# Evacuating the single heads of the seventh attention unit in whole 128-row blocks

**Profiler page.** How to read it: one execution, slowest core, us unless ns; L and a number is a source line. 1 busy time by engine, 2 the same in 40 slices (tenths; PEclk the granted TensorE clock), 3 DMA queues, 4 the chain that set the end, 5 groups by cost and what they waited for, 6 DMA issues and landing times.

```text
span 1351.3 us, 20737 instructions; the slowest of 8 cores (1347.5 to 1351.3 us)
## 1 busy us (share of the span) xinstructions
PE 1310.8 (97%) x6707; PEld 624.3 (46%) x6707; DVE 1008.0 (75%) x1640; ACT 767.1 (57%) x1289; POOL 97.6 (7%) x154
## 2 busy tenths in 40 slices
PE   3999999899999999999999999999999999999997
PEld 2555653444444444444444444444444444444445
DVE  2767657898777677677678789888787667676588
ACT  2667667898762651742768445543751742733765
POOL 3100001200000000000000000000000000000032
PEclk8999999999999999999999999999999999999999
DMA  9852428560022222222225132360132222223206
GB/s 255 181 145 70 111 56 185 168 201 1 1 48 47 48 34 45 47 48 49 51 72 143 32 61 36 54 180 1 21 54 36 48 48 48 46 34 63 48 16 250
DMA packets 28681, 103.98 MB, mean 77 GB/s; under 512 B 3888, under 2 KB 6304, under 8 KB 25376
## 3 DMA queue, kind: packets, MB, share of 16 engines
q0 software_dynamic: 16928, 58.99, 24.4%
q1 hardware_dynamic: 10960, 43.11, 9.5%
q10 hardware_dynamic: 688, 0.56, 0.1%
HBM read 131.63 MB, written 12.70 MB: 107 GB/s over the span
## 4 chain that ended last, share of the span: by engine, by line
PE 94%; DMA 3%; DVE 2%; issue 1%; ACT 1%; POOL 0%; DVEq 0%; SPq 0%; ACTq 0%; POOLq 0%
PE psum L404 94%; DMA arena<-wv 2%; DVE arena L422 1%; DMA arena<-scr 1%; DVE arena L425 1%; ACT arena L417 0%; DMA scr<-arena 0%; ACT arena L432 0%; POOL arena L438 0%; DVE arena L1131 0%; ACT arena L658 0%; DVE arena L555 0%; ACT psum L417 0%; SPq L438 0%; DVEq L366 0%
## 5 line engine op out<-in xcount | busy, mean ns | idle before, releaser
L404 PE MATMUL psum<-arena 128*128 128x512 bf16 (+6 forms) x6707 | 1310.8, 363 | 32.7 <-DMA arena<-cst 13.8
L404 PEld LDWEIGHTS psum<-arena 128*128 128x128 bf16 (+2 forms) x6707 | 624.3, 101 | 719.0 <-issue 78.3
L422 DVE TENSOR_TENSOR arena<-arena,psum 128x512 f32<-128x512 f32 (+2 forms) x328 | 226.9, 704 | 73.9 <-PE psum L404 68.1
L417 ACT ACTIVATE arena<-psum 128x512 bf16<-128x512 f32 (+3 forms) x296 | 190.8, 659 | 84.0 <-PE psum L404 73.6
L1131 DVE TENSOR_TENSOR arena<-arena 128x512 bf16<-128x512 bf16 (+1 forms) x454 | 229.1, 534 | 12.2 <-ACT arena L554 2.9
L422 DVE TENSOR_TENSOR arena<-arena 128x512 f32<-128x512 f32 (+4 forms) x215 | 181.9, 872 | 27.1 <-ACT arena L417 11.8
L417 ACT ACTIVATE psum<-psum 128x512 f32<-128x512 f32 x144 | 84.1, 584 | 202.6 <-PE psum L404 194.5
L422 DVE TENSOR_TENSOR psum<-arena,psum 128x512 f32<-128x512 f32 x144 | 100.2, 696 | 122.8 <-PE psum L404 111.4
L425 DVE SCALAR_TENSOR_TENSOR arena<-arena 128x512 bf16<-128x512 f32 (+4 forms) x210 | 157.0, 792 | 17.9 <-ACT arena L417 17.6
L432 ACT COPY arena<-psum 128x512 f32<-128x512 f32 (+1 forms) x177 | 105.1, 595 | 113.3 <-PE psum L404 109.6
L432 ACT CAST arena<-psum 128x512 bf16<-128x512 f32 (+2 forms) x132 | 81.4, 621 | 69.6 <-PE psum L404 68.4
(11 more groups left out here) (28 smaller groups left out, 114.3 us busy)
## 6 DMA issues: line engine op xcount, KB each, us to landing
arena<-wup POOLq DMA_DIRECT2D x32, 512.0 KB, 5.0
arena<-wdn POOLq DMA_DIRECT2D x32, 512.0 KB, 5.0
arena<-xT SPq DMA_DIRECT2D x8, 1024.0 KB, 24.5
arena<-arena SPq DMA_DIRECT2D x30, 256.0 KB, 3.1
arena<-scr SPq DMA_DIRECT2D x28, 256.0 KB, 4.5
arena<-xT POOLq DMA_DIRECT2D x6, 1024.0 KB, 11.9
arena<-win POOLq DMA_DIRECT2D x12, 512.0 KB, 5.4
outT<-arena SPq DMA_DIRECT2D x12, 512.0 KB, 2.8
```

What stands on the lines that cost most here:

```text
L404: i = e.matmul(o, lhsT=l, rhs=r, start=s0, stop=s1, skip_group_check=True)
L417: return p.op("act", lambda e: e.activation(out=out, in_=in_, func=func, **kw), R, W, c_act(n, ps) + (0.09 if scale is not None and not is ...
L422: return p.op(eng, lambda e: e.tensor_tensor(out=out, in0=in0, in1=in1, op=op), R, W, cost)
```

**Timings so far.**

- time, median of 3 runs: 1352.2 us (1351.55 to 1352.2)
- profiled execution, time: 1353.18 us
- profiled execution, span of the slowest core: 1351.3 us
- spans of the eight cores: 1347.5 to 1351.3 us
- TensorE (PE) busy: 1310.8 us, 97%
- VectorE (DVE) busy: 1008.0 us, 75%
- ScalarE (ACT) busy: 767.1 us, 57%
- chain that ended last: PE 94%, DMA 3%, DVE 2%

**Reference program.**

```python
outs, lses = [], []
for g in range(N_GROUPS):
    sl = slice(g * HEADS_PER_GROUP, (g + 1) * HEADS_PER_GROUP)
    radius = DIL_WINDOWS[g] // (2 * DIL_RATES[g])
    o_g, lse_g = dilated_window_group(q[:, :, sl], k[:, :, sl], v[:, :, sl], DIL_RATES[g], radius)
    outs.append(o_g)
    lses.append(lse_g)
wts = jax.nn.softmax(jnp.stack(lses, axis=0), axis=0)
o = jnp.concatenate([outs[g] * wts[g][..., None].astype(outs[g].dtype) for g in range(N_GROUPS)], axis=2)
return o.reshape(Bn, S, ATTN_WIDTH) @ w_o
```

**Modification.** A block of the seventh unit leaves its bank in one four-byte copy of all 128 rows, into a buffer of its own for each of the two heads (`full`). After the unit two additions of 1024 columns form the sum of the two heads' denominators in SBUF; the eighth unit adds its own to it. `finalize` writes the reciprocal to a small buffer on rows 0 to 63 and multiplies three times 64 rows, the seventh unit's from the four-byte numerators.

```diff
@@ buffers
+        full = [dtots[2], B(U_HT + 8192, 4096, True)]
+        rec = [B(U_HT + 6144 + 1024 * i, 1024, True) for i in range(2)]
@@ evacuate
+                if nl == 1 and u == 6:
+                    buf = full[lanes[0][0]]
+                    CP(tv(buf.ap), bv(PS(bo)), [PR(bo)], [buf.r(*rng)], 512, more=more / 2)
+                    return
                 if nl == 1:
                     CP(tv(oT[u].ap[rows]), bv(PS(bo, rows=hs(0))), [PR(bo, 0)], [oT[u].r(*rng, half=half)], 512, more=more)
                     d = tv(dtot.ap[hs(1)])
-                    if first:
-                        CP(d, bv(PS(bo, rows=hs(1))), [PR(bo, 1)], [dtot.r(*rng, half=1)], 512, more=more / 2)
-                    else:
-                        TT("dve", d, d, bv(PS(bo, rows=hs(1))), ALU.add,
-                           [PR(bo, 1), dtot.r(*rng, half=1)], [dtot.r(*rng, half=1)], 512)
+                    TT("dve", d, d, bv(PS(bo, rows=hs(1))), ALU.add,
+                       [PR(bo, 1), dtot.r(*rng, half=1)], [dtot.r(*rng, half=1)], 512)
                     return
@@ finalize
             if 7 in units:
                 b, rb = dtot.ap[64:128, lo:lo + n], dtot.r(lo, lo + n, 1)
                 ACT(b, b, AF.Ln, [rb], [rb], n, ps=False)
-                ACT(dtot.ap[0:64, lo:lo + n], b, AF.Exp, [rb], [dtot.r(lo, lo + n, 0)], n, scale=-1.0, ps=False)
-                ACT(b, b, AF.Exp, [rb], [rb], n, scale=-1.0, ps=False)
-            else:
-                ACT(a, a, AF.Ln, [r_], [r_], n, ps=False)
-                ACT(a, a, AF.Exp, [r_], [r_], n, scale=-1.0, ps=False)
+                rc = rec[lo // n % 2]
+                ACT(rc.ap[0:64], b, AF.Exp, [rb], [rc.r(half=0)], n, scale=-1.0, ps=False)
+                for h in range(2):
+                    o, rr = oT[6].ap[64 * h:64 * h + 64, lo:lo + n], oT[6].r(lo, lo + n, half=h)
+                    TT("dve", o, full[h].ap[0:64, lo:lo + n], rc.ap[0:64], ALU.mult,
+                       [full[h].r(lo, lo + n, 0), rc.r(half=0)], [rr], n)
+                o, rr = oT[7].ap[0:64, lo:lo + n], oT[7].r(lo, lo + n, half=0)
+                TT("dve", o, o, rc.ap[0:64], ALU.mult, [rr, rc.r(half=0)], [rr], n)
+                return
+            ACT(a, a, AF.Ln, [r_], [r_], n, ps=False)
+            ACT(a, a, AF.Exp, [r_], [r_], n, scale=-1.0, ps=False)
@@ unit_att, after the seventh unit's blocks (DEN_PRI = 6500)
+                p.pri = DEN_PRI
+                for lo in range(0, 2048, 1024):
+                    a, b = (full[h].ap[64:128, lo:lo + 1024] for h in range(2))
+                    ra = full[0].r(lo, lo + 1024, 1)
+                    TT("dve", a, a, b, ALU.add, [ra, full[1].r(lo, lo + 1024, 1)], [ra], 1024)
```

More of the change, by code:

```diff
@@ L54 @@
 OUT_AFTER = 11
+DEN_PRI = 6500
 PAIRED = [(3, 1), (2, 3), (1, 2), (1, 1), (4, 1)]
```

**After the run.** Change in run time: -0.17%.

The changed kernel takes 1350.14 us against 1352.26 us (medians of 20 runs each): ratio 0.9983, 95% interval 0.9976 to 0.999, a gain of 2.1 us. The profiled execution took 1348.96 us.

The account below looks back on a forecast made before the run. Outside the attention TensorE was taken as the bound (97% busy), with gains only in the seventh unit's stretch. About 1.2 us idle plus 1.1 us clock made 2.3 us less: 1349.9 us, range 1345.5 to 1353.5.

Parts of the forecast that it names:

- the two terms of the forecast: In the seventh unit: about 1.2 us of TensorE idle time and about 1.1 us of clock loss won, 2.3 us together.
- Most of the instruction time lies beside TensorE: Seventh unit and end: net about 7.2 us less over ScalarE and VectorE, most of it not reaching TensorE.
- 1.2 us of idle time and 1.1 us of clock: Between 270 and 280 us: the larger part of 1.7 us idle, and a third to a half of 2.7 us clock loss.
- a limit of 1.7 us: Between 270 and 280 us TensorE is busy 8.26 of 10 us, so at most 1.7 us of idle can be won.
- the two waits of TensorE that the prediction put down to casts: In the seventh unit's blocks TensorE was said to wait 1.03 and 0.46 us on casts of 1.28 us.
- The chain of denominators: Seventh unit: eight denominators form one chain of copies and additions into one buffer; no size of its own given.
- The other side: sums late, the eighth unit's bank held: New order, late sums on VectorE: eighth unit's first bank held 2 to 3 us longer, 1355 us; chance of slower 0.17.

**Why the prediction was right.**

The forecast was 2.3 us less, with a range of 1345.5 to 1353.5 us; the measured change is 2.1 us less, at 1350.14 us. The mechanism, fewer and shorter evacuations of the seventh unit's PSUM banks, was right. That the two terms of the forecast add up to the measured size is luck, as told below.

Lost time means here: the time since the start of the seventh unit's blocks (the copies of the value columns just before them) less the matmul columns that TensorE issued in it, at one column per cycle of 2.4 GHz. The count comes out full where TensorE never waits: between 20 and 40 us after the start it loses 0.1 to 0.2 us more.

The main cause of the gain is that a block of the seventh unit leaves PSUM in one instruction of 1.09 us where it took a cast of 1.28 and a copy or addition of 1.07 us. With the casts cut to 8 of 512 columns and 0.17 us (the other numerators are left out), and the old order and chain kept, the kernel before took 0.9984 of its time. On a core with the full clock it had lost 4.6 us after 20 us, as the changed kernel had (4.5 to 4.6), against 7.2 us before: the whole gain. On average over the eight cores, from the start of the blocks to the end, it won 1.5 of 2.3 us; six of its cores had a low clock for 6.8 us within the blocks, and two of the changed kernel's. With the changed kernel's copies split into two of 64 rows, and its order kept, 4.2 us were lost again and the ratio to before was 1.0013. Whether the longer hold of a bank or the ScalarE time in front of the exponentials carries more of it was not separated: the split copies show waits of TensorE for both (1.23 and 1.13 us).

Point by point:

- **Most of the instruction time lies beside TensorE.** The prediction took about 10 us off ScalarE and VectorE and let 2.3 us of it reach TensorE. Right. The evacuations take 8 x (1.28 + 1.07 - 1.09) = 10.1 us less of ScalarE and VectorE, and 2.3 us of it reach the end.
- **1.2 us of idle time and 1.1 us of clock.** The sum was right by luck, its terms were not, and this step of the prediction failed. It took the slowest core's busy time of 8.26 of 10 us as a limit of 1.7 us on what idle time could give back, and the lowered clock as a second, separate loss. In the first 14 us of the blocks a core with the full clock was idle for 4.39 us before and 1.94 us after: 2.45 us, all of it idle time. The lowered clock cost little before. Four cores had about 10 us at 1.2 GHz within the blocks (a mean clock of 0.63 over the 14 us) and took 1084.75 us on average from the blocks' start to the end; two with about 7 us of it took 1084.3 us, and the two with the full clock throughout took 1084.65 us. Lost time after 20 us, a finer measure, was 7.7 us on average for the four and 7.2 us with the full clock: 0.5 us. A slower TensorE mostly filled time in which it would have waited for an evacuation or an exponential. The section "HAM oscillation — how this bites in real kernels" of the Trainium skill's page "TensorE: Matmul & The Clock Gate" counts half of the throttled time as lost, for a kernel measured there; before the change this trace does not agree (0.5 of 10 us). A reading was off as well: the two waits of TensorE that the prediction put down to casts (1.03 and 0.46 us) ended with the copies of denominators behind them, the second instruction of a block.
- **What the busy share says.** On a core with a mean clock of 0.63 TensorE was busy 12.14 of the first 14 us, on one with the full clock 9.61, and the busier one was 0.5 us behind in columns. This share misled the prediction. The section "Identifying the Most-Contended Engine" of the Trainium skill's page "Perfetto Trace Analysis" says that the matmul busy share is no good measure of the distance to the peak; the trace agrees, with these two numbers, though the page's reason is that pipelined matmuls look smaller, and here a lower clock made the share larger.
- **After the change the clock does count.** Two cores with 6.8 us at 1.2 GHz within the blocks (0.76 over the 14 us) took 1083.75 us to the end, two with 3.4 us of it 1081.9 us, and four with the full clock there 1081.8 us. So on two cores about 2.0 us of what could be won are still lost (1.7 us by lost time after 20 us).
- **The chain of denominators.** The prediction named it without a price. With the changed kernel's order held, waiting copy for copy costs 2.25 us (2.1 us by lost time after 20 us at the full clock). But cutting the chain alone, with two instructions a block, gave 1.0025 of the time before, in an order laid out anew that put six of eight denominators on ScalarE. And the whole gain in the blocks came with the chain in place when the casts were shortened, as it did when one copy a block was chained and the order laid out for it: 4.2 us lost after 20 us. So the chain is no source of the gain; in the changed kernel's own order it is a condition of it.
- **The other side: sums late, the eighth unit's bank held.** It did not happen: the two sums took 1.22 us each, and TensorE lost only 0.1 to 0.2 us between 20 and 40 us after the blocks' start. The risk was real: with the same copies chained by declared dependencies, the order laid out anew lost 3 us of TensorE at the finishing of the heads.

What stays open: which of the two effects of a long evacuation, the held bank or the ScalarE time, counts for more; what the new order of TensorE is worth by itself; and why cores took the low clock within the blocks in one execution and before them in another. Differences of under 1 us in the time to the end should not be read from single cores: behind the blocks, from one and the same matmul on, cores of one execution of the kernel before differed by up to 1.2 us.

**What to carry to other kernels.**

In a stretch where matmuls wait for the evacuation of few PSUM banks, count the instructions by which a bank is emptied, and let one instruction take all rows; what it costs to put things right afterwards in SBUF may lie beside TensorE. Before adding a clock loss to an idle loss, compare a core that had the full clock in that stretch with one that had not: if both end nearly alike, the clock is no large term of the sum. Compare kernels at like clock too: with short casts the average over eight cores fell 0.8 us short of the change, and cores at like clock did not within the blocks. Where a program lays out its order by itself, hold the order fixed in an experiment, or an edit of eight copies is measured together with whatever the new order does long after them.

**What the runs showed of the hardware.**

Rows cost next to nothing here: a strided four-byte copy of 512 columns out of PSUM took 1.07 us with 64 rows (before) and 1.09 us with 128 (after), on ScalarE and VectorE alike. The step between the elements written does cost: the same cast of 64 rows and 512 columns to two bytes took 0.58 us on ScalarE into adjacent elements (eighth unit) and 1.28 us into every fourth element (seventh unit). And the four-byte copy into every fourth element, with twice the step in bytes, was faster than the two-byte cast (1.07 against 1.28 us). The Trainium skill's page "SBUF — State Buffer", section "Door 1: The DMA port swizzle (why `[64,N]` ≈ `[32,N]`)", says that two accesses to one 16-byte line reach full bandwidth. The two-byte cast has two to a line and the four-byte copy one, and the cast is the slower one and takes more than twice the 0.58 us of adjacent elements, so the measurement differs.
